# Spatial bias of a gated mixing layer: from matmul rows to a VectorE addition in PSUM and a 33rd row

## The chip, the cores and the metric

The kernel runs on one NeuronCore of a Trainium2 chip. The metric is the device time of one execution in microseconds (us). Three runs of the kernel before took 1558.85, 1560.71 and 1560.59 us, median 1560.59 us.

## The reference, cut to what matters

The program is one inference step of a two-layer decoder trunk: a prompt of 512 tokens and a sample of 8 sequences with 4 tokens each (32 tokens) go through a gated spatial-mixing layer and a feed-forward layer, then a sparse-attention layer and a second feed-forward layer. The change concerns the first layer only.

```
def chunk_gmlp(x, w_in, ln_g, ln_b, w_s, b_s, w_out):     # x: tokens x 1024
    uv = gelu(x @ w_in)                                   # 4096 columns
    u, v = uv[..., :2048], uv[..., 2048:]
    v = layernorm(v, ln_g, ln_b)
    # chunks of 128 tokens (prompt) or of 4 (sample), 8 groups of 256 channels
    sv[t, g, :] = sum over s <= t of w_s[g, t, s] * v[s, g, :]  +  b_s[g, t]
    return (u * sv) @ w_out, v
```

All data are float32. The spatial bias `b_s[g, t]` depends on the group and on the position in the chunk, not on the channel.

## The kernel before, in words

**Layout.** Activations are kept transposed: channels lie on the 128 partitions and the T = 544 tokens (512 of the prompt, then 32 of the sample) along the free axis. The large projections are computed as three float32r products (high by high, low by high, high by low part). Weights come in items of 256 output columns by 1024 rows (1 MB): the SP queue loads an item into `raw`, ScalarE writes its high part (`split`, line 1468), VectorE subtracts to get the low part (`split`, line 1964, 2.3 us), and TensorE multiplies (line 718, 96 products of 272 columns for one item, about 12.1 us).

**v.** The v half of the projection is computed first, with tokens on partitions, into `vt` (five tiles of 128 rows: four of the prompt, and one whose first 32 rows are the sample and whose other rows are set by GpSimd at the start). ScalarE applies gelu, VectorE gathers statistics, ScalarE normalises, 512 columns (two groups) at a time (`normalise`), and VectorE applies gain and bias of the layernorm (`finish`: five multiplications, line 2183, and five additions, line 2188, of 0.68 us each).

**u and the mixing.** Two halves c = 0, 1 with four quarters q each make eight groups g = 4c + q. For each group TensorE computes u (`mix_in`, line 718) into PSUM banks 0 to 3, and then the spatial product (`mix_spatial`) into banks 4 to 7. For each of the two channel tiles mt of a group, `mix_spatial` multiplies the four prompt chunks of `vt` by the masked spatial matrix `wsT` (line 912) into bank 4 + 2 mt, and the sample tile by a block-diagonal 32 x 32 matrix `bd` (line 914) into bank 5 + 2 mt. Ahead of these stand the **bias products**: `bsr` holds the biases of the eight groups as a high part in rows 0 to 7 and a low part in rows 32 to 39, and `pick` has ones in the two rows of the group. A product of the picked rows with `bsr` (line 905, 512 columns, and line 907, 32 columns, once for each mt) puts the bias on all partitions of the bank, and the spatial products accumulate on it.

**VectorE's order.** VectorE works strictly in the order in which its program is written. For a quarter it runs: `mix_scale` twice (line 2163: u from PSUM times the inverse deviation, which frees banks 0 to 3, semaphore `free[0]`), `split` of the next weight item but one, and `mix_multiply`: for each mt it waits for the spatial product and the gelu of u, multiplies 512 prompt columns (line 2172) and 32 sample columns (line 2173, which frees banks 4 to 7, `free[1]`), and stores u as a high and a low part (lines 2024, 2025). A `link(...)` makes VectorE wait for the end of the instruction before the next one. `finish(1)` stands between `mix_multiply(0, 0)` and `mix_multiply(0, 1)`, `finish(2)` ahead of the `mix_scale` of quarter (0, 2), and `finish(3)` ahead of the one of quarter (1, 0).

**Who waits for whom.** `mix_in` of the next group needs `free[0]`, `mix_spatial` needs `free[1]` of the group before and the `finish` of its own channels. Quarter (0, 1) is interleaved: its first `mix_in` half, then the spatial product of (0, 0) (`first_spatial`), then its second half. `first_spatial` also waits for `bd` (`x_evd`) and for the five instructions that make `pick` and `bsr` (`s_br`; lines 2201 to 2209). The bias rows come by two DMAs of 4 KB on the SP queue (line 581).

Of the kernel before, what the change touches and what calls it, by code (L numbers as in the profile page):

```python
# [14 lines left out]
P = 128  # L15
# [135 lines left out]
def build_program(nc, x_prompt, x_sample, cache_kv_cmp, cache_kv_slc, state_kv_win, page_table,  # L151
# [9 lines left out]
    def at(name, addr, shape, dt=F32):  # L161
        return nc.alloc_sbuf_tensor_at(name, shape, dt, offset=addr)

    def sem(name):
        return ctx.enter_context(nc.semaphore(name))
# [40 lines left out]
    bd = at("bd", A_X + 4096, [P, GA, TD])  # L206
    bsrow = at("bsrow", A_X + 5120, [40, P])
    bsr = at("bsr", A_X + 5632, [P, P], F32R)
    pick = at("pick", A_X + 6144, [P, GA], F32R)
    late = at("late", A_X, [P, C_LATE])  # L210
# [96 lines left out]
    x_tr, x_evd, x_eva = sem("x_transposed"), sem("x_stored_dve"), sem("x_stored_act")  # L307
    s_bd, s_bdw, s_br = sem("bd_product"), sem("wst_ready"), sem("bias_rows_ready")
    sq_ready, acc_ready, sum_done = sem("squares_ready"), sem("squares_added"), sem("squares_summed")
# [95 lines left out]
    def mix_half(c, q, spatial, mt):  # L405

        if c == 0 and q < 2:
            return 2 * at_mix[c][1] + (((1, 2), (3, 6)), ((4, 5), (7, 8)))[spatial][q][mt]
        return 2 * (at_mix[c][1] + 2 * q + spatial) + mt + 1
# [117 lines left out]
    def _(sp):  # L527
# [51 lines left out]
        sp.dma_start(early[:, :], c_early).then_inc(s_misc, 16)  # L579
        for g0 in (0, 32):  # L580
            sp.dma_start(bsrow[g0:g0 + GA, :], a_b_spatial[0]).then_inc(s_bias, 16)
        sp.dma_start(ptab[:, :], page_table.rearrange("(o b) g -> o (b g)", o=1)).then_inc(s_ptab, 16)
# [126 lines left out]
    def _(pe):  # L709
# [189 lines left out]
        def mix_spatial(c, q):  # L899
            g = 4 * c + q  # L900
            pe.wait_ge(v_fin, TT * (g // 2 + 1))
            row = pick[:, g:g + 1].to_broadcast([P, P])
            pe.wait_ge(free[1], 2 * (at_mix[c][2] + q) + 2)
            for mt in range(2):
                pe.matmul(PS[:, 4 + 2 * mt, :], row, bsr[:, :].unsqueeze(1).to_broadcast([P, QT, P]),
                          start=True, stop=False)
                pe.matmul(PS[:, 5 + 2 * mt, 0:TD], row, bsr[:, 0:TS].unsqueeze(1).to_broadcast([P, NB, TS]),
                          start=True, stop=False)
            for mt in range(2):
                f0 = g * CW + mt * P  # L910
                for ch in range(QT):
                    pe.matmul(PS[:, 4 + 2 * mt, ch * P:ch * P + P], vt[:, ch, f0:f0 + P], wsT[:, g, :],  # L912
                              start=False, stop=(ch == QT - 1))
                pe.matmul(PS[:, 5 + 2 * mt, 0:TD], vt[:, QT, f0:f0 + P], bd[:, g, :],
                          start=False, stop=True).then_inc(halves, 1)

        mix_in(0, 0, mid=spread_and_turn)
        diagonal_blocks()
        def first_spatial():
            pe.wait_ge(x_evd, TT + 1)  # L920
            pe.wait_ge(s_br, 5)
            mix_spatial(0, 0)
# [537 lines left out]
    def _(act):  # L1460
# [27 lines left out]

        def rows_evac(dst, func):
            def evac(i, s, unit, use):  # L1490
                c = bass.ds((2 * i + s) * CW, CW)
                act.wait_ge(halves, 2 * unit + 1)
                for t in range(QT):
                    ins = act.activation(dst[:, t, c], PS[:, 4 * s + t // 2, t % 2 * CW:t % 2 * CW + CW], func,
                                         scale=stats[:, C_RS + t:C_RS + t + 1])
                ins.then_inc(free[s], 1)
                act.wait_ge(halves, 2 * unit + 2)
                act.activation(dst[:, QT, c], PS[:, 4 * s + 3, 0:CW], func,
                               scale=stats[:, C_RS + QT:C_RS + TT]).then_inc(free[s], 1)
            return evac  # L1500
# [92 lines left out]
        act.wait_ge(f_ready, 1)  # L1593
        segment_few(at_v, 4, rows_evac(vt, ACT.Gelu_apprx_tanh), part_v, 0, False)

# [4 lines left out]
        def normalise(c):  # L1600

            for t in range(TT):
                v = vt[:, t, 512 * c:512 * c + 512]
                act.activation(v, v, ACT.Identity, bias=stats[:, 40 + t:41 + t],
                               scale=stats[:, 32 + t:33 + t]).then_inc(v_norm, 1)

# [351 lines left out]
    def _(dve):  # L1958
# [206 lines left out]
        def mix_multiply(c, q):  # L2165

            item, unit, use, up = at_mix[c]
            u = mix_gate(c, q)
            for mt in range(2):
                dve.wait_ge(halves, mix_half(c, q, 1, mt))  # L2170
                dve.wait_ge(g_act, up + 2 * q + mt + 1)
                link(dve.tensor_tensor(u[:, mt, 0:TP], u[:, mt, 0:TP], PS[:, 4 + 2 * mt, :], ALU.mult))
                dve.tensor_tensor(u[:, mt, TP:T], u[:, mt, TP:T], PS[:, 5 + 2 * mt, 0:TD],
                                  ALU.mult).then_inc(free[1], 1)
                dve.wait_ge(free[1], 2 * (use + q) + mt + 3)
                store(pair_of(c), 2 * q + mt, mt, u)

        def finish(c, mid=None):

            v = [vt[:, t, 512 * c:512 * c + 512] for t in range(TT)]  # L2180
            for t in range(TT):
                dve.wait_ge(v_norm, TT * c + t + 1)
                link.put(dve.tensor_tensor(v[t], v[t], ln_gb[:, 0, 512 * c:512 * c + 512], ALU.mult))
            link.settle()
            if mid is not None:
                mid()
            for t in range(TT):
                dve.tensor_tensor(v[t], v[t], ln_gb[:, 1, 512 * c:512 * c + 512], ALU.add).then_inc(v_fin, 1)

        mix_scale(0, 0, 0)  # L2190
        for n in range(2):
# [4 lines left out]
        finish(0, mid=lambda: mix_scale(0, 0, 1))  # L2196
        link(dve.memset(bd[:, :, :], 0.0))
        dve.wait_ge(s_bd, 1)
        dve.tensor_tensor(bd[0:TD, :, :], PS[0:TD, 6, 0:GA * TD].rearrange("p (g t) -> p g t", g=GA),
                          early[0:TD, C_BD:C_BD + TD].unsqueeze(1).to_broadcast([TD, GA, TD]), ALU.mult).then_inc(x_evd, 1)  # L2200
        dve.tensor_tensor(pick[:, :], ident[:, 0:GA], ident[:, 32:32 + GA], ALU.add).then_inc(s_br, 1)
        dve.memset(bsr[:, :].bitcast(F32), 0.0).then_inc(s_br, 1)
        dve.wait_ge(s_br, 2)
        dve.wait_ge(s_bias, 32)
        for g0 in (0, 32):
            dve.tensor_copy(bsr[g0:g0 + GA, :], bsrow[g0:g0 + GA, :]).then_inc(s_br, 1)
        dve.wait_ge(s_br, 4)
        rest = bsr[32:32 + GA, :]
        dve.tensor_tensor(rest, bsrow[32:32 + GA, :], rest.bitcast(F32), ALU.subtract).then_inc(s_br, 1)
        mix_scale(0, 1, 0)  # L2210
# [490 lines left out]
    def _(pool):  # L2701
        pool.memset(vt[:, QT, :], 0.0)
        def few_tokens(few, g):
# [76 lines left out]
```

## Time and profile before

| what | value |
|---|---|
| median of three runs | 1560.59 us (1558.85 to 1560.71) |
| the profiled execution: time, span of its trace | 1559.75 us, 1558.0 us |
| TensorE matmul busy | 1518.8 us (97%) |
| VectorE busy | 1053.3 us (68%) |
| ScalarE busy | 644.4 us (41%) |
| mean granted TensorE clock | 0.998 |
| mixing stage (u and spatial products) | about 122 to 244 us of the span |

The page lists, for each engine, busy time over the span. "Idle before" in a row is the time in which the engine had nothing to do just before the instruction, with the instruction that released it. The chain that ended last is followed back from the last instruction, at each step to what released it. PE is TensorE, PEld its weight loads, DVE VectorE, ACT ScalarE, POOL GpSimd, SP the engine whose queue issues the loads.

### The profile page before, as it was taken

What the parts mean: (1) busy time and instruction counts of PE and PEld (TensorE: products, weight loads), DVE (VectorE), ACT (ScalarE), POOL (GpSimd) and SP (SyncE); (2) the same over time, 40 slices, a digit from 0 to 9 for tenths busy, and PEclk for the clock granted to TensorE, in tenths of its full rate; (3) what the DMA queues carried; (4) which work ended last, traced back from release to release, by engine and by line L of the source; (5) the groups of instructions that cost most, each with busy time, mean ns of one, the idle gap of its engine ahead of it and who ended that gap; (6) DMA issues with size and microseconds to landing.
All of it is one profiled execution on the core that took longest, in us unless ns stands there. A gap on an engine that the chain in (4) does not pass through costs nothing.

```text
span 1558.0 us, 31091 instructions
## 1 busy us (share of the span) xinstructions
PE 1518.8 (97%) x12766; PEld 1437.3 (92%) x12766; DVE 1053.3 (68%) x1566; ACT 644.4 (41%) x1111; POOL 94.5 (6%) x155
## 2 busy tenths in 40 slices
PE   7999999999999999999999898998899999999998
PEld 6999999999999999999999766776699999999998
DVE  5337754358877869756256787877667969678952
ACT  6335321233323324335343667676553324333421
POOL 0000000000000000000000124553000000000000
PEclk9999999999999999999999999999999999999999
DMA  5248322232132323232325603104542222323231
GB/s 170 82 151 267 110 63 81 98 100 91 55 108 68 123 82 107 80 111 82 103 66 158 173 27 137 56 2 136 137 109 84 93 82 88 116 69 122 78 106 65
DMA packets 135819, 157.14 MB, mean 101 GB/s; under 512 B 11802, under 2 KB 119634, under 8 KB 135282
## 3 DMA queue, kind: packets, MB, share of 16 engines
q1 hardware_dynamic: 135618, 155.42, 31.7%
q8 instruction: 86, 1.41, 0.4%
q14 instruction: 35, 0.29, 0.1%
q10 hardware_dynamic: 80, 0.02, 0.0%
HBM read 149.58 MB, written 14.16 MB: 105 GB/s over the span
## 4 chain that ended last, share of the span: by engine, by line
PE 87%; DVE 7%; ACT 3%; issue 1%; DMA 1%; SPq 0%; POOL 0%; DVEq 0%; ACTq 0%
PE PS L718 40%; PE PS L957 21%; PE PS L748 10%; PE PS L1231 2%; PE PS L1246 2%; PE PS L1148 2%; PE PS L1203 1%; PE PS L755 1%; DVE wl L1964 1%; PE PS L1111 1%; PE PS L912 1%; PE PS L1214 1%; DMA cache<-in_state_kv_win 1%; PE PS L1356 0%; PE PS L1124 0%
## 5 line engine op out<-in xcount | busy, mean ns | idle before, releaser
L1468 ACT ACTIVATE wh<-raw 128x2048 fp32r<-128x2048 f32 (+2 forms) x90 | 143.5, 1594 | 227.1 <-PE PS L718 140.5
L1964 DVE TENSOR_TENSOR wl<-raw,wh 128x2048 fp32r<-128x2048 f32 (+2 forms) x90 | 170.2, 1891 | 58.3 <-ACT wh L1468 58.1
L2018 DVE TENSOR_TENSOR hT<-PS,hT 128x544 f32<-128x544 f32 (+1 forms) x104 | 75.1, 722 | 135.0 <-PE PS L718 134.4
L957 PE MATMUL PS<-opL,whA 128*128 128x272 f32 x512 | 148.5, 290 | 0.0
L957 PE MATMUL PS<-opH,whA 128*128 128x272 f32 x512 | 147.7, 288 | 0.3 <-DVE wlB L2271 0.3
L957 PE MATMUL PS<-opH,wlA 128*128 128x272 f32 x512 | 147.7, 288 | 0.0
L718 PE MATMUL PS<-act0h,wh 128*128 128x272 f32 x640 | 133.4, 290 | 0.4 <-DVE sg L2163 0.4
L718 PE MATMUL PS<-act0l,wh 128*128 128x272 f32 x640 | 132.3, 288 | 0.0
L718 PE MATMUL PS<-act0h,wl 128*128 128x272 f32 x640 | 132.3, 288 | 0.0
L748 PE MATMUL PS<-wh,act0h 128*128 128x256 f32 x448 | 128.4, 287 | 0.0
L748 PE MATMUL PS<-wh,act0l 128*128 128x256 f32 x448 | 126.3, 282 | 0.0
L748 PE MATMUL PS<-wl,act0h 128*128 128x256 f32 x448 | 126.3, 282 | 0.0
L957 PE MATMUL PS<-opL,whB 128*128 128x272 f32 x384 | 111.5, 290 | 0.0
L957 PE MATMUL PS<-opH,wlB 128*128 128x272 f32 x384 | 110.7, 288 | 0.0
L957 PE MATMUL PS<-opH,whB 128*128 128x272 f32 x384 | 110.6, 288 | 0.0
L718 PEld LDWEIGHTS PS<-act0h,wh 128*128 128x128 f32 x640 | 100.3, 188 | 0.7 <-issue 0.5
L718 PEld LDWEIGHTS PS<-act0l,wh 128*128 128x128 f32 x640 | 100.2, 188 | 0.0
L718 PEld LDWEIGHTS PS<-act0h,wl 128*128 128x128 f32 x640 | 100.2, 188 | 0.0
L957 PEld LDWEIGHTS PS<-opH,whA 128*128 128x128 f32 x512 | 96.6, 189 | 0.8 <-DVE wlB L2271 0.8
L957 PEld LDWEIGHTS PS<-opH,wlA 128*128 128x128 f32 x512 | 96.4, 188 | 0.0
L957 PEld LDWEIGHTS PS<-opL,whA 128*128 128x128 f32 x512 | 96.1, 188 | 0.0
L718 PE MATMUL PS<-f1h,wl 128*128 128x272 f32 x448 | 92.7, 288 | 0.0
(399 smaller groups left out, 3882.1 us busy)
## 6 DMA issues: line engine op xcount, KB each, us to landing
raw<-in_ffn_w_gate SPq DMA_DIRECT2D x44, 512.0 KB
raw<-in_ffn_w_up SPq DMA_DIRECT2D x44, 512.0 KB
raw<-in_a_w_in SPq DMA_DIRECT2D x32, 512.0 KB
raw<-in_ffn_w_down SPq DMA_DIRECT2D x64, 256.0 KB
raw<-in_a_w_out SPq DMA_DIRECT2D x16, 512.0 KB
crows<-in_cache_kv_cmp SPq DMA_DIRECT2D x32, 256.0 KB, 3.0
cache<-in_state_kv_win SPq DMA_DIRECT2D x8, 1024.0 KB, 7.4
out_kv_win_sample<-in_state_kv_win SPq DMA_DIRECT2D x8, 1016.0 KB
```

The source lines that it names most:

```text
L718: mm = pe.matmul(PS[:, 4 * ps + 2 * mt + h, 0:HALF], W[:, rs, k, mt * P:mt * P + P], Xp[:, k * T + h * HALF:k * T + h * HALF + HALF], star ...
L748: mm = pe.matmul(PS[:, 4 * ps + t // 2, t % 2 * CW:t % 2 * CW + CW], Xp[:, a:a + P], W[:, rs, k, :], start=(k == 0 and W is wh and Xp is x ...
L755: mm = pe.matmul(PS[c:c + 32, 4 * r + 2, 0:CW], few[:, k, :], raw[:, r, k, :], start=(k < 4), stop=(k >= 4))
L912: pe.matmul(PS[:, 4 + 2 * mt, ch * P:ch * P + P], vt[:, ch, f0:f0 + P], wsT[:, g, :], start=False, stop=(ch == QT - 1))
L957: mm = pe.matmul(PS[:, bank, 0:HALF], w, X[:, x, k, :], start=(k == 0 and not last and X is opH), stop=(k == 3 and last))
L1111: tr = pe.transpose(PS[:, 2 * (m % 2) + p, pg * P:pg * P + P], rows, ident)
L1148: mm = pe.matmul(PS[:, 4 + y % 2, 0:n], W2[:, y % 2, l, :], x[:, :, l, :], start=(l == 0), stop=(l == 7))
L1231: tr = pe.transpose(PS[:, 5 + n % 3, c0 + kt * P:c0 + kt * P + P], probs_at(v, g2)[:, kt * P:kt * P + P], ident)
L1246: mm = pe.matmul(PS[64 * g2:64 * g2 + 64, 4, 0:P], kvtok[:, kt, c0:c0 + HD], turned_at(v, g2)[:, kt * P:kt * P + P], start=(br == 0 and kt ...
L1468: act.activation(wh[:, rs, 0:kn, :], raw[:, rs, 0:kn, :], ACT.Copy).then_inc(w_hi, 1)
L1964: dve.tensor_tensor(wl[:, rs, 0:kn, :], raw[:, rs, 0:kn, :], wh[:, rs, 0:kn, :].bitcast(F32), ALU.subtract).then_inc(w_ready, 1)
L2018: dve.tensor_tensor(h, psum_u(s, mt), h, ALU.add).then_inc(free[s], 1)
```

## The change

The biases no longer pass through TensorE as products. Each part:

- **Products.** The four bias products of each `mix_spatial` (lines 905 and 907) are gone; the spatial products write their banks instead of accumulating.
- **Prompt.** The biases of all groups are loaded to all 128 partitions (`biasb`, 512 KB by one broadcast DMA, in memory that holds the last tiles of an operand of the second half later). In `mix_multiply`, ahead of each multiplication with the spatial product, VectorE adds the 128 biases of the group to the 4 x 128 columns in PSUM, in place, and waits for the end of it (`link`).
- **Sample.** Row 32 of `bd` holds the bias of the group and position, once for each sequence, and row 32 of the sample's `vt` tile is 1.0 (GpSimd sets the rows to 1.0 instead of 0.0). To leave row 32 alone, ScalarE and VectorE now work on the first 32 rows of this tile. VectorE writes the row of `bd` before it masks the blocks.
- **Setup.** `pick`, `bsr`, their five instructions and the semaphore `s_br` are gone.

```
@@ shared memory
-    bsrow = at("bsrow", A_X + 5120, [40, P])
-    bsr = at("bsr", A_X + 5632, [P, P], F32R)
-    pick = at("pick", A_X + 6144, [P, GA], F32R)
+    bsrow = at("bsrow", A_X + 5120, [40, GA, TS])
+    biasb = at("biasb", A_P2 + 30720, [P, GA, P])
@@ SP queue
-        for g0 in (0, 32):
-            sp.dma_start(bsrow[g0:g0 + GA, :], a_b_spatial[0]).then_inc(s_bias, 16)
+        sp.dma_start(bsrow[32:33, :, :], a_b_spatial[:, :, 0:TS]).then_inc(s_bias, 16)
+        sp.dma_start(biasb[:, :, :].rearrange("p g t -> p (g t)"),
+                     a_b_spatial.rearrange("o g t -> o (g t)").to_broadcast([P, GA * P])).then_inc(s_bias, 16)
@@ TensorE, mix_spatial
-            row = pick[:, g:g + 1].to_broadcast([P, P])
             pe.wait_ge(free[1], 2 * (at_mix[c][2] + q) + 2)
-            for mt in range(2):
-                pe.matmul(PS[:, 4 + 2 * mt, :], row, bsr[:, :].unsqueeze(1).to_broadcast([P, QT, P]),
-                          start=True, stop=False)
-                pe.matmul(PS[:, 5 + 2 * mt, 0:TD], row, bsr[:, 0:TS].unsqueeze(1).to_broadcast([P, NB, TS]),
-                          start=True, stop=False)
...
-                              start=False, stop=(ch == QT - 1))
+                              start=True, stop=True)
                 pe.matmul(PS[:, 5 + 2 * mt, 0:TD], vt[:, QT, f0:f0 + P], bd[:, g, :],
-                          start=False, stop=True).then_inc(halves, 1)
+                          start=True, stop=True).then_inc(halves, 1)
@@ TensorE, first_spatial
-            pe.wait_ge(s_br, 5)
@@ ScalarE, rows_evac (m = TD for v) and normalise
-                act.activation(dst[:, QT, c], PS[:, 4 * s + 3, 0:CW], func,
-                               scale=stats[:, C_RS + QT:C_RS + TT]).then_inc(free[s], 1)
+                act.activation(dst[0:m, QT, c], PS[0:m, 4 * s + 3, 0:CW], func,
+                               scale=stats[0:m, C_RS + QT:C_RS + TT]).then_inc(free[s], 1)
...
-                v = vt[:, t, 512 * c:512 * c + 512]
+                m = P if t < QT else TD
+                v = vt[0:m, t, 512 * c:512 * c + 512]
@@ VectorE, mix_multiply
+                bias = biasb[:, 4 * c + q, :].unsqueeze(1).to_broadcast([P, QT, P])
+                wide = PS[:, 4 + 2 * mt, :].rearrange("p (c t) -> p c t", c=QT)
                 dve.wait_ge(halves, mix_half(c, q, 1, mt))
+                link(dve.tensor_tensor(wide, wide, bias, ALU.add))
                 dve.wait_ge(g_act, up + 2 * q + mt + 1)
                 link(dve.tensor_tensor(u[:, mt, 0:TP], u[:, mt, 0:TP], PS[:, 4 + 2 * mt, :], ALU.mult))
@@ VectorE, finish: the fifth tile's operands have 32 rows instead of 128
@@ VectorE, setup after finish(0)
         link(dve.memset(bd[:, :, :], 0.0))
+        dve.wait_ge(s_bias, 32)
+        link.put(dve.tensor_copy(bd[32:33, :, :].rearrange("o g (b t) -> o g b t", b=NB),
+                                 bsrow[32:33, :, :].unsqueeze(2).to_broadcast([1, GA, NB, TS])))
+        link.settle()
         dve.wait_ge(s_bd, 1)
         dve.tensor_tensor(bd[0:TD, :, :], ...).then_inc(x_evd, 1)
-        dve.tensor_tensor(pick[:, :], ident[:, 0:GA], ident[:, 32:32 + GA], ALU.add).then_inc(s_br, 1)
-        dve.memset(bsr[:, :].bitcast(F32), 0.0).then_inc(s_br, 1)
-        dve.wait_ge(s_br, 2)
-        dve.wait_ge(s_bias, 32)
-        for g0 in (0, 32):
-            dve.tensor_copy(bsr[g0:g0 + GA, :], bsrow[g0:g0 + GA, :]).then_inc(s_br, 1)
-        dve.wait_ge(s_br, 4)
-        rest = bsr[32:32 + GA, :]
-        dve.tensor_tensor(rest, bsrow[32:32 + GA, :], rest.bitcast(F32), ALU.subtract).then_inc(s_br, 1)
@@ GpSimd
-        pool.memset(vt[:, QT, :], 0.0)
+        pool.memset(vt[:, QT, :], 1.0)
```

## Rows read from the trace of the kernel before

**Rows 1.** The page: busy time by engine, and the chain that ended last.
```profile
PE 1518.8 (97%) x12766; PEld 1437.3 (92%) x12766; DVE 1053.3 (68%) x1566; ACT 644.4 (41%) x1111; POOL 94.5 (6%) x155
...
PE 87%; DVE 7%; ACT 3%; issue 1%; DMA 1%; SPq 0%; POOL 0%; DVEq 0%; ACTq 0%
```

**Rows 2.** Busy time in two stretches: us, PE, PEld, DVE, ACT, POOL (instructions), PEclk, DMA, GB/s.
```profile
142.00:154.00 12.00, 12.00 (x101) 11.83 (x99) 11.34 (x18) 1.53 (x4) 0.00 (x0) 1.00 1.02 327
154.00:170.00 16.00, 15.58 (x126) 15.41 (x126) 15.73 (x25) 5.89 (x7) 0.00 (x0) 1.00 0.46 157
```

**Rows 3.** The chain that ended last, 90 to 262 us: start, us, what.
```profile
142.42 0.04 DVE sg L2163
...
168.70 0.65 DVE sg L2163
```

**Rows 4.** Timeline of PE, third mixing product: start, us, what, count, idle before.
```profile
166.06 0.40 PE L905 MATMUL PS<-bsr,pick 128*128 128x512 f32 x1
...
166.66 1.14 PE L912 MATMUL PS<-wsT,vt 128*128 128x128 f32 x8
...
168.75 0.31 PE L914 MATMUL PS<-bd,vt 128*128 128x32 f32 x2
169.48 0.49 PE L718 MATMUL PS<-act0h,wh 128*128 128x272 f32 x2 [0.42 <-DVE sg L2163]
```

**Rows 5.** Timeline of PE, after the product of quarter (1,0).
```profile
199.38 0.50 PE L718 MATMUL PS<-act0h,wh 128*128 128x272 f32 x2
```

**Rows 6.** Timeline of DVE through the mixing stage.
```profile
140.28 0.41 DVE L2199 TENSOR_TENSOR bd<-PS,early 32x256 f32<-32x256 f32 x1
...
142.42 0.73 DVE L2163 TENSOR_TENSOR sg<-PS,rsb 128x544 f32<-128x544 f32 x1 [0.70 <-PE PS L718]
...
161.13 0.19 DVE L2173 TENSOR_TENSOR sg<-sg,PS 128x32 f32<-128x32 f32 x1
...
168.62 1.35 DVE L2163 TENSOR_TENSOR sg<-PS,rsb 128x544 f32<-128x544 f32 x2
...
181.83 0.72 DVE L2163 TENSOR_TENSOR sg<-PS,rsb 128x544 f32<-128x544 f32 x1 [2.29 <-PE PS L718]
...
197.55 1.35 DVE L2163 TENSOR_TENSOR sg<-PS,rsb 128x544 f32<-128x544 f32 x2
```

**Rows 7.** The picked-row product with 512 columns: ns min/median/max, first and last start.
```profile
L905 PE MATMUL PS<-bsr,pick x16: 387/435/481, 142.2 to 241.6; 128*128 128x512 f32 x16
```

**Rows 8.** DVE group that adds into PSUM in place: busy, mean ns, idle before.
```profile
L2594 DVE TENSOR_TENSOR PS<-PS,late 128x512 f32<-128x512 f32 x16 | 11.2, 700 | 3.5 <-PE PS L1214 3.5
```

**Rows 9.** Timeline of DVE, one such add and what waits for it.
```profile
1020.56 0.70 DVE L2594 TENSOR_TENSOR PS<-PS,late 128x512 f32<-128x512 f32 x1 [0.39 <-PE PS L1214]
1021.29 1.22 DVE L2595 TENSOR_REDUCE hstn<-PS 128x4 f32<-128x1024 f32 x1
```

**Rows 10.** Busy time and granted clock in three late stretches, columns as in rows 2.
```profile
1113.30:1116.60 3.30, 0.57 (x13) 0.14 (x1) 0.95 (x5) 2.83 (x14) 0.00 (x0) 1.00 0.13 24
1116.70:1120.00 3.30, 3.25 (x27) 2.68 (x31) 1.85 (x5) 0.81 (x3) 0.00 (x0) 0.50 0.00 0
...
1082.60:1085.90 3.30, 1.69 (x16) 1.20 (x20) 2.77 (x9) 3.28 (x13) 0.00 (x0) 1.00 0.00 0
```

**Rows 11.** Timeline of PE: two pairs of one product, before and after 1120.1 us.
```profile
1119.30 0.42 PE L1335 MATMUL PS<-spare,PTd 128*32 128x128 f32 x1
...
1119.50 0.42 PE L1335 MATMUL PS<-spare,PTd 128*32 128x128 f32 x1
...
1120.24 0.27 PE L1335 MATMUL PS<-spare,PTd 128*32 128x128 f32 x1
...
1120.35 0.27 PE L1335 MATMUL PS<-spare,PTd 128*32 128x128 f32 x1
```

**Rows 12.** Timeline of the SP queue: DMA issues before the mixing weights.
```profile
84.80 0.94 SPq L581 DMA_DIRECT2D bsrow<-in_a_b_spatial  x2
...
97.44 0.41 SPq L532 DMA_DIRECT2D raw<-in_a_w_in  x1
```

More of the change, by code:

```diff
@@ L307, in build_program @@
     x_tr, x_evd, x_eva = sem("x_transposed"), sem("x_stored_dve"), sem("x_stored_act")
-    s_bd, s_bdw, s_br = sem("bd_product"), sem("wst_ready"), sem("bias_rows_ready")
+    s_bd, s_bdw = sem("bd_product"), sem("wst_ready")
     sq_ready, acc_ready, sum_done = sem("squares_ready"), sem("squares_added"), sem("squares_summed")
@@ L1487, in partials, with rows_evac @@
             act.activation(part[0][:, s, :], PS[:, 4 * s + 2, 0:CW], ACT.Copy).then_inc(f_hi, 1)
-        def rows_evac(dst, func):
+        def rows_evac(dst, func, m=P):
             def evac(i, s, unit, use):
@@ L1593, in _ @@
         act.wait_ge(f_ready, 1)
-        segment_few(at_v, 4, rows_evac(vt, ACT.Gelu_apprx_tanh), part_v, 0, False)
+        segment_few(at_v, 4, rows_evac(vt, ACT.Gelu_apprx_tanh, TD), part_v, 0, False)
         act.wait_ge(v_var, 1)
@@ L1602, in normalise @@
             for t in range(TT):
-                v = vt[:, t, 512 * c:512 * c + 512]
-                act.activation(v, v, ACT.Identity, bias=stats[:, 40 + t:41 + t],
-                               scale=stats[:, 32 + t:33 + t]).then_inc(v_norm, 1)
+                m = P if t < QT else TD
+                v = vt[0:m, t, 512 * c:512 * c + 512]
+                act.activation(v, v, ACT.Identity, bias=stats[0:m, 40 + t:41 + t],
+                               scale=stats[0:m, 32 + t:33 + t]).then_inc(v_norm, 1)
         normalise(0)
@@ L2178, in finish @@
         def finish(c, mid=None):
-            v = [vt[:, t, 512 * c:512 * c + 512] for t in range(TT)]
+            m = [P] * QT + [TD]
+            v = [vt[0:m[t], t, 512 * c:512 * c + 512] for t in range(TT)]
             for t in range(TT):
                 dve.wait_ge(v_norm, TT * c + t + 1)
-                link.put(dve.tensor_tensor(v[t], v[t], ln_gb[:, 0, 512 * c:512 * c + 512], ALU.mult))
+                link.put(dve.tensor_tensor(v[t], v[t], ln_gb[0:m[t], 0, 512 * c:512 * c + 512], ALU.mult))
             link.settle()
@@ L2187, in finish @@
             for t in range(TT):
-                dve.tensor_tensor(v[t], v[t], ln_gb[:, 1, 512 * c:512 * c + 512], ALU.add).then_inc(v_fin, 1)
+                dve.tensor_tensor(v[t], v[t], ln_gb[0:m[t], 1, 512 * c:512 * c + 512], ALU.add).then_inc(v_fin, 1)
         mix_scale(0, 0, 0)
```

## The prediction, made before the changed kernel ran

> **What bounds the kernel now.** I read the page first: TensorE is busy for 1518.8 us, 97% of the span, and makes up 87% of the chain that ended last [rows 1]. By that average any work taken from TensorE is a gain and VectorE, at 68%, has room. The average doesn't decide here. The second view is busy time by stretch: from 142 to 154 us VectorE is busy for 11.34 of 12.00 us, from 154 to 170 for 15.73 of 16.00 [rows 2]. In this one part of the mixing stage it is as full as TensorE. The third view, the chain, shows why it matters: from 142.42 to 168.70 us, between one `mix_scale` and a later one, the chain runs through VectorE [rows 3], 26 us of queued work with no wait on TensorE in it (`split`, `mix_multiply`, `finish(1)`, `split`, `mix_multiply`, `finish(2)`). The fourth is TensorE's timeline at its end: the product of quarter (0,2) ends at 168.75 + 0.31 = 169.06, and the next `mix_in`, of quarter (0,3), starts at 169.48 after 0.42 us of idleness, released by the `mix_scale` on VectorE [rows 4]. So VectorE is already the later of the two there, and the change gives it more to do and TensorE less. Elsewhere in the mixing stage TensorE is the bound: VectorE waits 2.29 us for it at 181.83 [rows 6].
>
> **What the change removes.** For each group the bias products take TensorE from 166.06 to 166.66, 0.60 us [rows 4]. With 16 of the wide ones [rows 7], two for each group, that is 8 x 0.60 = 4.8 us. This would be the gain if TensorE were the bound throughout.
>
> **What it adds on VectorE.** There are 16 additions of 128x512, in place in PSUM with one operand broadcast from SBUF. The kernel has that form in its attention stage: 700 ns [rows 8], and from its start to that of an instruction that waits for its end 1021.29 - 1020.56 = 0.73 us [rows 9]. I take 0.735 us. The bounds are 0.64 us (as if the next instruction did not wait) and 0.80 us (a worse overlap at the semaphore); the row is of the same shape, so I stay by it. It is 1.47 us for each group.
>
> **Where it lies on the path, first place.** Two groups' `mix_multiply`, hence four additions, lie between 142.42 and 168.62. The start at 142.42 is set by TensorE (VectorE waited 0.70 us for it) [rows 6] and doesn't move: the first bias product comes after that half. So the `mix_scale` of (0,2) moves by 4 x 0.735 = **2.94 us**, from 168.62 to 171.56, and `mix_in` of (0,3), which starts 169.48 - 168.62 = 0.86 us after it, to 172.42. TensorE meanwhile has three groups' bias products less, 1.8 us, and is through at 169.06 - 1.8 = 167.26. It then stands for 5.15 us. The wait before it, of the product of (0,2) for `free[1]`, stays short of deciding: the second multiplication of (0,1) ends at 161.13 + 0.19 + 2.94 = 164.26, and TensorE gets there at 166.06 - 1.2 = 164.86 [rows 4, 6], with 0.6 us to spare.
>
> **Second place.** From here I count from TensorE again, since VectorE waits for the end of `mix_in` of (0,3) (181.83, then 2.94 us later) [rows 6]. `mix_multiply` of (0,3), with 1.47 us more, and `finish(3)` stand ahead of the `mix_scale` of (1,0), which begins at 197.55 before [rows 6] and at 197.55 + 2.94 + 1.47 = 201.96 after. `mix_in` of (1,1) follows 0.86 us later, at 202.82. Before, it started at 199.38 [rows 5] with VectorE 0.97 us early; TensorE, with two bias groups less, would be ready at 199.38 + 2.94 - 1.2 = 201.12. It stands for 1.7 us, and the shift grows to 202.82 - 199.38 = **3.44 us**. The products of (0,3) and (1,0) are thus spared for nothing.
>
> **Third.** After that there is no `finish`, VectorE has gaps of several us in each quarter, and TensorE is the bound: the bias products of (1,1), (1,2) and (1,3) come off the path, -1.8 us. What is left after the mixing stage is 3.44 - 1.8 = **+1.64 us**. Later stages depend on their predecessors throughout, so I carry it to the end.
>
> **Edits that I cost at nothing.** The row of `bd` (one partition, 256 elements, after a wait for the DMA) is written ahead of the masking at 140.28, which took 0.41 us [rows 6]; another such operation would put the end at 141.1, ahead of the 142.2 at which TensorE asks for it [rows 7] and the 142.42 of `mix_scale`. Without this cover it would cost its 0.4 us. The five setup instructions that go stood in the same cover, so they bring nothing. The 512 KB broadcast takes the place of a 4 KB DMA issued at 84.80, and the next weight load on that queue is issued at 97.44 [rows 12], when TensorE has let go of a buffer; the bias is first needed at 140.28. Twelve us of queue and 43 us of landing cover it; if they did not, `first_spatial` would start late by what is missing. Working on 32 rows instead of 128 shortens nothing: duration goes with elements per row, as with the 0.41 us for 32x256 [rows 6]. The ones of GpSimd cost what the zeros cost.
>
> **The clock.** The pause of 5.15 us has a price of its own. In the stretch from 1113.30 to 1116.60 TensorE was busy for 0.57 of 3.30 us, and the next 3.30 us were granted 0.50, the lower level of 1.2 GHz [rows 10]. There one product followed its like after 1119.50 - 1119.30 = 0.20 us, later after 1120.35 - 1120.24 = 0.11 us [rows 11], so 45% of the work is lost. A stretch of that length at the lower level costs between nothing (if it falls inside the pause) and 3.30 x 0.45 = 1.5 us. In the case of before nearly all of it fell on work (3.25 us busy [rows 10]); here a part may fall into the longer pause, so I take **1.2 us**. The second pause, 1.7 us, is like the stretch from 1082.60, where TensorE was busy for 1.69 of 3.30 us and the clock stayed at 1.00 [rows 10]; I cost it at nothing. The Trainium skill has the rule too (TensorE: Matmul & The Clock Gate, section "HAM oscillation — how this bites in real kernels"): a wait between bursts of matmuls throws the clock back to 1.2 GHz, so that the next burst starts cold. By that rule the first pause costs its 1.2 us and the change ends 2.8 us later; if only the row at 1082.60 held, 1.6 us later.
>
> **Sum.** 2.94 + 0.50 - 1.8 + 1.2 = +2.8 us on the profiled execution of 1559.75 us (span 1558.0 and 1.75 around it), which gives 1562.6. This execution lies 0.84 us under the median of 1560.59; on the median the same difference gives **1563.4 us**. About 0.2%, 3.1 us, is what a measurement of this kernel can tell from no change, so my forecast is "within 0.2%", on its upper edge.
>
> **Rivals.**
> (a) The clock doesn't fall after the pause: +1.6 us, 1562.2. For it speaks that a half-busy stretch left the clock alone [rows 10]; against it that this pause is longer than any in the trace after the first load.
> (b) The clock falls at both pauses, and the first drop lies on work throughout: 1.64 + 1.5 + 1.5 = +4.6 us, 1565.2, slower. The place is `mix_in` of (0,3) and of (1,1); it decides when the second pause is long enough, and there I have a single row against it [rows 10]. With the first drop whole and the second half inside work it passes 3.1 us already.
> (c) The addition costs more than the row: six of them are on the path (four, then two), so with 0.80 us instead of 0.735 it is 0.4 us more; with the drop, 1563.8. It passes 3.1 us from 0.79 us on.
> (d) TensorE is the bound and the additions hide: -4.8 us, 1555.8, faster. The page's shares speak for it [rows 1], the 0.42 us of idleness and the chain against it [rows 3, 4].
>
> **How the numbers follow.** One drop as costed 0.50, (a) 0.22, (b) 0.15, (c) 0.09, (d) 0.04. Of the first about a third lies over 3.1 us, since the drop may cost 1.5 us and the runs of before differ by 1.9 us; of (a) a twentieth; (b) all and (c) most. Slower: 0.17 + 0.01 + 0.15 + 0.07 = 0.40. Faster is (d), 0.04, and 0.56 is left for within 0.2%. The range leaves out (d) and the tails: from (a) less 1.2 us of spread, 1561.0, to (b) and a little, 1565.4.
>
> **What would show it.** Right: VectorE's in-place additions of 0.70 us, 16 of them; no idleness of VectorE between 142.4 and 172; `mix_in` of (0,3) at about 172.4 after some 5 us of TensorE idleness, released by `mix_scale`; a second pause of some 1.7 us near 201; granted clock of 0.50 for some 3 us near 172; the next `mix_in` after the last product about 1.6 us later than before, plus what the clock costs. Wrong: no pause there, or one much shorter (then VectorE wasn't the bound); additions far from 0.70 us; a wait for the bias DMA at 140; a difference that arises after the mixing stage.

## The result, and the profile after

The changed kernel takes 1564.60 us (median of 8 runs, 1562.95 to 1567.16), the kernel before 1560.36 us in the 8 runs beside them (1558.33 to 1560.76). The ratio is 1.0029, 95% interval 1.0020 to 1.0037: slower by about 4.2 us. The range of the prediction (1561.0 to 1565.4) holds it; the likeliest class, within 0.2%, does not.

Busy time by engine and the chain that ended last, in the page of the changed kernel (compare [rows 1]):

```profile
PE 1515.6 (97%) x12734; PEld 1435.1 (92%) x12734; DVE 1063.8 (68%) x1578; ACT 644.3 (41%) x1111; POOL 95.0 (6%) x155
...
PE 88%; DVE 8%; ACT 2%; issue 1%; DMA 0%; POOL 0%; DVEq 0%; SPq 0%; ACTq 0%
```

TensorE has 3.2 us less to do and VectorE 10.5 us more. Neither number tells the outcome, so on to the place. For the whole study I measure the **mixing stage** from the first transposition of the spatial weights to the first product of the output projection. These are the two marks in TensorE's timeline of the kernel before, with the start of the bias product of quarter (0,3) between them:

```profile
128.52 1.04 PE L884 MATMUL PS<-cst,wsraw 128*128 128x128 f32 x8
...
181.63 0.39 PE L905 MATMUL PS<-bsr,pick 128*128 128x512 f32 x1
...
244.16 0.50 PE L718 MATMUL PS<-act1h,wh 128*128 128x272 f32 x2
```

The stage lasts 244.16 - 128.52 = 115.64 us, and `mix_in` of (0,3), 169.48 [rows 4] to 181.63, lasts 12.15 us. TensorE's timeline of the changed kernel:

```profile
127.76 1.04 PE L884 MATMUL PS<-cst,wsraw 128*128 128x128 f32 x8
...
165.94 0.31 PE L908 MATMUL PS<-bd,vt 128*128 128x32 f32 x2
171.60 0.79 PE L718 MATMUL PS<-act0h,wh 128*128 128x272 f32 x2 [5.36 <-DVE sg L2157]
172.19 0.65 PE L718 MATMUL PS<-act0l,wh 128*128 128x272 f32 x2
172.64 0.66 PE L718 MATMUL PS<-act0h,wl 128*128 128x272 f32 x2
...
185.64 1.05 PE L906 MATMUL PS<-wsT,vt 128*128 128x128 f32 x8
...
203.86 0.49 PE L718 MATMUL PS<-act0h,wh 128*128 128x272 f32 x2 [1.68 <-DVE sg L2157]
...
246.56 0.50 PE L718 MATMUL PS<-act1h,wh 128*128 128x272 f32 x2
```

The stage lasts 246.56 - 127.76 = 118.80 us, **3.16 us more**. (This trace began 0.76 us quicker, so positions are compared from the first mark.) `mix_in` of (0,3) starts 43.84 us behind the mark, before 40.96: +2.88 us. TensorE stood for 5.36 us there and for 1.68 us ahead of `mix_in` of (1,1), each time released by a `mix_scale` (DVE sg). And the product between the pauses lasts 185.64 - 171.60 = 14.04 us in place of 12.15. Its pairs of matmuls follow each other after 0.45 us (172.19, 172.64), where it is 0.25 us at full clock (204.19 and 204.44 in the same trace). Granted clock by stretch (columns as in [rows 2]):

```profile
142.00:154.00 12.00, 12.00 (x102) 12.00 (x101) 11.69 (x19) 0.70 (x2) 0.00 (x0) 1.00 1.06 348
...
169.00:171.60 2.60, 0.00 (x0) 0.03 (x1) 2.60 (x6) 0.11 (x1) 0.00 (x0) 0.50 0.00 0
171.60:175.70 4.10, 4.10 (x18) 4.10 (x19) 1.57 (x2) 2.98 (x3) 0.00 (x0) 0.50 0.00 0
175.80:179.00 3.20, 3.20 (x27) 3.20 (x27) 3.06 (x6) 0.00 (x0) 0.00 (x0) 1.00 0.21 43
```

PEclk, the last but two of the columns, is 0.50 (the level of 1.2 GHz) from 169.0 to 175.7 us: first for the rest of the pause, then for 4.2 us of work. From 175.8 it is 1.00 again. VectorE from 142 to 154 is busy for 11.69 of 12.00 us (11.34 before). Its timeline:

```profile
139.46 0.28 DVE L2197 COPY bd<-bsrow 1x256 f32<-1x256 f32 x1
139.78 0.41 DVE L2201 TENSOR_TENSOR bd<-PS,early 32x256 f32<-32x256 f32 x1
141.66 0.72 DVE L2157 TENSOR_TENSOR sg<-PS,rsb 128x544 f32<-128x544 f32 x1 [1.48 <-PE PS L718]
...
144.50 0.69 DVE L2167 TENSOR_TENSOR PS<-PS,biasb 128x512 f32<-128x512 f32 x1
145.23 0.69 DVE L2169 TENSOR_TENSOR sg<-sg,PS 128x512 f32<-128x512 f32 x1
...
163.28 0.19 DVE L2170 TENSOR_TENSOR sg<-sg,PS 128x32 f32<-128x32 f32 x1
...
170.75 1.34 DVE L2157 TENSOR_TENSOR sg<-PS,rsb 128x544 f32<-128x544 f32 x2
```

The row of `bd` (139.46) and its mask (139.78) are done at 140.2, the second `mix_scale` waits for TensorE until 141.66, and from there VectorE runs without a pause to the `mix_scale` at 170.75. An addition is 144.50 to 145.23 with the wait for its end, 0.73 us. `mix_multiply` of (0,1) starts its last product at 163.28; its store and `finish(2)` fill the time up to 170.75. All sixteen additions:

```profile
L2167 DVE TENSOR_TENSOR PS<-PS,biasb x16: 680/692/693, 144.5 to 252.9; 128x512 f32<-128x512 f32 x16
```

The median, 692 ns, is 8 ns below the row it was priced from [rows 8].

The spans differ by 1561.7 - 1558.0 = 3.7 us: -0.76 ahead of the stage, +3.16 in it, and +1.68 in the attention stage, which experiment 5 explains; the rest, -0.3 to -0.4, is behind the last matmul.

### The profile page after: what moved, and what is told of

Read it like the earlier page. It is cut to its first block, busy times and chain, and to the rows that moved or that the text cites. A ratio compares the mean times of both kernels' runs of the same rounds, so it can differ in the third digit from the quotient of the medians.

```text
span 1561.7 us, 31038 instructions
## 1 busy us (share of the span) xinstructions
PE 1515.6 (97%) x12734; PEld 1435.1 (92%) x12734; DVE 1063.8 (68%) x1578; ACT 644.3 (41%) x1111; POOL 95.0 (6%) x155
## 4 chain that ended last, share of the span: by engine, by line
PE 88%; DVE 8%; ACT 2%; issue 1%; DMA 0%; POOL 0%; DVEq 0%; SPq 0%; ACTq 0%
PE PS L718 40%; PE PS L950 21%; PE PS L748 11%; PE PS L1224 2%; PE PS L1239 2%; PE PS L1141 2%; PE PS L1196 1%; PE PS L755 1%; PE PS L1104 1%; DVE wl L1958 1%; PE PS L1207 1%; DVE vt L2181 1%; PE PS L1281 1%; DVE vt L2186 0%; PE PS L1296 0%
```

## The experiments

Stage is the length between the two marks, minus the 115.64 us of before. The column "clock" is what `mix_in` behind a pause took beyond its length of before (12.15 us for (0,3), 12.1 for (1,1)), and the last but one is the stage without it. Ratios are against the kernel before, with their 95% intervals.

| kernel | pauses of TensorE, us | stage | clock | stage without it | ratio |
|---|---|---|---|---|---|
| changed | 5.36, 1.68 | +3.16 | 1.89 | +1.27 | 1.0029 [1.0020, 1.0037] |
| changed, again | 5.35, 1.68 | +5.49 | 2.70 + 1.52 | +1.27 | 1.0026 [1.0017, 1.0036] |
| pause filled | 0.60, 1.68 | +1.27 | 0 | +1.27 | 1.0005 [0.9996, 1.0014] |
| no additions | 2.43, 0.21 | -1.66 | 1.48 | -3.14 | 0.9991 [0.9982, 1.0000] |
| no first additions | 2.42, 1.68 | -1.74 | 0 | -1.74 | 0.9993 [0.9984, 1.0002] |
| before plus additions | 3.36, 0.33 | +5.85 | 2.45 | +3.40 | 1.0033 [1.0021, 1.0046] |
| sample row only | 1.03 | -1.27 | 0 | -1.27 | 0.9990 [0.9981, 0.9999] |
| half and half | 1.0 | -3.11 | 0 | -3.11 | 0.9984 [0.9975, 0.9993] |
| scale inside finish | 2.36 | -2.09 | 1.46 | -3.55 | 0.9974 [0.9965, 0.9983] |
| mixed, reordered | none | -5.22 | 0 | -5.22 | 0.9967 [0.9955, 0.9979] |
| before, reordered | none | -0.65 | 0 | -0.65 | 0.9991 [0.9982, 1.0000] |

**1. No additions at all.**

```
-                link(dve.tensor_tensor(wide, wide, bias, ALU.add))
```

> The changed kernel without any of the 16 additions (the prompt's spatial bias is left out; the sample's stays). Theory (VectorE's order sets the start of mix_in of quarters (0,3) and (1,1)): mix_in of (0,3) starts when it did before, after a pause of 0.42 + 3 x 0.69 = 2.5 us, mix_in of (1,1) 0.97 us earlier than before after a pause of 0.4 us, and the last three groups save 3 x 0.69 us. Against the kernel before: -3.0 us, and up to 1.5 us of that lost if the 2.5 us pause drops the clock. Rival (TensorE is the bound everywhere, the additions cost by touching PSUM): all eight bias products count, 8 x 0.69 = -5.5 us, and no pause over 0.5 us.

TensorE's timeline:

```profile
169.05 0.49 PE L718 MATMUL PS<-act0h,wh 128*128 128x272 f32 x2 [2.43 <-DVE sg L2157]
...
182.68 1.05 PE L906 MATMUL PS<-wsT,vt 128*128 128x128 f32 x8
...
199.43 0.49 PE L718 MATMUL PS<-act0h,wh 128*128 128x272 f32 x2 [0.21 <-DVE sg L2157]
```

`mix_in` of (0,3) starts 169.05 - 128.14 (the first mark in this trace) = 40.91 us behind the mark, as before (40.96), though TensorE was ready 2.43 us sooner: three groups' bias products were spared for nothing. It then took 13.63 us instead of 12.15, with the granted clock at 0.50 from 170.2 to 173.6 us: the clock. Without that the stage is 3.14 us shorter, where the theory had 3.0 and the rival 5.5. So even with additions that cost nothing, taking the products from TensorE would have been worth some 3 us and not 5.5.

**2. No additions for quarters (0,0) and (0,1).**

```
-                link(dve.tensor_tensor(wide, wide, bias, ALU.add))
+                if c or q >= 2:
+                    link(dve.tensor_tensor(wide, wide, bias, ALU.add))
```

> The changed kernel without the additions of quarters (0,0) and (0,1) only (their prompt bias is left out). Theory: only the additions ahead of a finish on the path count. mix_in of (0,3) starts as before (pause 2.5 us instead of 5.4), mix_in of (1,1) 0.5 us later than before after 1.7 us of pause, then 3 x 0.69 us are saved: -1.6 us against the kernel before, up to 1.5 us worse if the clock drops. Against the changed kernel that is 3 to 6 us less for 4 additions of 0.73 us = 2.9 us. Rival (each addition costs alike wherever it stands): a quarter of the additions is gone, so a quarter of what all additions cost.

```profile
168.46 0.49 PE L718 MATMUL PS<-act0h,wh 128*128 128x272 f32 x2 [2.42 <-DVE sg L2157]
...
198.76 0.49 PE L718 MATMUL PS<-act0h,wh 128*128 128x272 f32 x2 [1.68 <-DVE sg L2157]
```

The pauses are 2.42 and 1.68 us, as computed, and the clock over this part of the stage:

```profile
164.00:175.00 11.00, 8.58 (x71) 8.49 (x71) 8.40 (x11) 3.09 (x3) 0.00 (x0) 1.00 0.00 0
```

It stayed at 1.00 after a pause as long as that of experiment 1. The stage is 1.74 us shorter than before (theory 1.6). Against the changed kernel without its clock term (+1.27) that is 3.0 us for four additions, 0.75 us each; twelve others were left in place. All sixteen are worth 1.27 + 3.14 = 4.41 us (experiment 1), of which a quarter would be 1.1. The rival is out: what an addition costs depends on where it stands.

**3. The pause filled with idle products.**

```
+                if g == 2 and mt == 1:
+                    for _ in range(11):
+                        pe.matmul(PS[:, 7, 64:320], ident, cst[:, 0:256], start=True, stop=True)
                 pe.matmul(PS[:, 5 + 2 * mt, 0:TD], vt[:, QT, f0:f0 + P], bd[:, g, :],
```

> The changed kernel with 11 idle float32 products of 256 columns on TensorE ahead of the last sample product of group 2, into columns of the bank that nobody reads, about 4.7 us of work where TensorE stood for 5.4 us. Theory (the drop of the clock after the pause costs 1.9 us): no 0.50 near 169 to 176 us, mix_in of (0,3) takes 12.15 us again instead of 14.04, and the time is 1.3 to 1.9 us below the changed kernel's, though TensorE has more to do. Rival (the clock is not what costs, or the lower level comes from something else than the pause): no change, or a loss by what the idle products overrun.

```profile
166.44 4.91 PE L910 MATMUL PS<-cst 128*128 128x256 f32 x22
...
172.09 0.49 PE L718 MATMUL PS<-act0h,wh 128*128 128x272 f32 x2 [0.60 <-DVE sg L2160]
```

The idle products (L910) take the place of the pause and leave 0.60 us of it. The granted clock over them and over `mix_in` of (0,3):

```profile
166.40:171.20 4.80, 4.80 (x25) 4.23 (x25) 4.77 (x8) 0.00 (x0) 0.00 (x0) 1.00 0.00 0
172.00:184.00 12.00, 11.91 (x95) 11.94 (x96) 8.80 (x13) 3.43 (x4) 0.00 (x0) 1.00 0.27 89
```

No lower level, `mix_in` of (0,3) as long as before, and the stage 1.27 us longer than before instead of 3.16. TensorE does 4.9 us more work, and `mix_in` of (0,3) starts 43.83 us behind the first mark, as in the changed kernel (43.84): VectorE was not held up or helped, so the difference in the stage is the clock. The rival is out. It was not the luck of one trace either: the mean granted clock was 0.994 to 0.997 in all 11 runs of this kernel and 0.990 to 0.993 in all 18 of the changed one. The ratio falls from 1.0029 to 1.0005, 3.7 us, more than the 1.3 to 1.9 expected; in the traces 1.89 us of it lie in the mixing stage and 1.7 in the attention stage (experiment 5).

**4. The sample's row alone.** The prompt's bias goes through the wide product as before, the sample's through row 32 of `bd`.

```
+                for mt in range(2):
+                    pe.matmul(PS[:, 4 + 2 * mt, :], row, bsr[:, :].unsqueeze(1).to_broadcast([P, QT, P]),
+                              start=True, stop=False)
...
-                link(dve.tensor_tensor(wide, wide, bias, ALU.add))
+                if not True:
+                    link(dve.tensor_tensor(wide, wide, bias, ALU.add))
```

> The sample's part of the change alone: row 32 of the block matrix for the sample, the prompt's bias by the picked-row product of 512 columns as before, no additions (the broadcast is still loaded, unused). Theory: the narrow products take about 0.02 to 0.05 us each between wide ones, so nothing over 0.5 us in all, and the setup is longer by one copy of 0.3 us, which may delay the first spatial product by 0.1 us: within 0.6 us of the kernel before. Rival (the bias DMA or the longer setup costs): over 1 us slower, with a wait near 140 us.

The expectation (within 0.6 us) was missed: the stage is 1.27 us shorter. TensorE's timeline of one group:

```profile
180.91 0.63 PE L912 MATMUL PS<-bsr,pick 128*128 128x512 f32 x2
181.37 1.05 PE L917 MATMUL PS<-wsT,vt 128*128 128x128 f32 x8
...
183.52 0.50 PE L723 MATMUL PS<-act0h,wh 128*128 128x272 f32 x2
```

A group takes 183.52 - 180.91 = 2.61 us, where it took 184.46 - 181.63 = 2.83 us before (184.46 is the start of the `mix_in` that follows). The two narrow products of 32 columns cost 0.22 us together. In TensorE's timeline of before a narrow one starts 0.03 us ahead of its successor and looks free; what it costs shows at its neighbours: two wide ones in a row are through after 181.37 - 180.91 = 0.46 us, with narrow ones between them after 0.60, and the eight spatial products behind them take 0.89 us instead of 0.98. Five groups on the path make 1.1 of the 1.27 us. The same group takes 187.78 - 185.64 = 2.14 us in the changed kernel, so the whole bias of a group was worth 2.83 - 2.14 = 0.69 us, not the 0.60 us between the first product and the first spatial one.

**5. The clock and the stages in a second trace of the changed kernel.**

> The changed kernel once more, for its clock and stages in a second trace. Theory: mix_in of (0,3) again 40.96 + 2.9 us after the turned spatial weights, after a pause of 5.4 us, a drop of the clock behind it in the next product of 96 in every trace, though of another length than before (cost 0.7 to 1.9 us): mixing stage 2.0 to 3.2 us longer than the kernel before's 115.64 us; the difference in the attention stage, 1.7 us in the first trace, comes out differently, since it goes with where the half clock falls there. Rival (the attention stage is slower for a reason of the change): 1.7 us there again with the clock in the same place.

```profile
171.53 0.79 PE L718 MATMUL PS<-act0h,wh 128*128 128x272 f32 x2 [5.35 <-DVE sg L2157]
...
186.38 1.05 PE L906 MATMUL PS<-wsT,vt 128*128 128x128 f32 x8
...
204.60 0.49 PE L718 MATMUL PS<-act0h,wh 128*128 128x272 f32 x2 [1.68 <-DVE sg L2157]
```

```profile
171.50:177.60 6.10, 6.07 (x27) 6.10 (x28) 3.54 (x4) 3.00 (x3) 0.00 (x0) 0.50 0.00 0
177.80:186.00 8.20, 8.20 (x67) 8.20 (x67) 5.00 (x10) 0.66 (x1) 0.00 (x0) 1.00 0.39 131
...
205.10:208.30 3.20, 3.20 (x16) 3.20 (x16) 0.69 (x1) 2.48 (x3) 0.00 (x0) 0.50 0.19 41
```

The pauses are the same to 0.01 us, the clock is not: 0.50 over 6.1 us of work in `mix_in` of (0,3) (6.2 us with the edges of the windows), which takes 14.85 us (+2.70), and again after the second pause, for another 1.52 us. That the clock falls at both pauses is the rival (b) of the prediction, in this execution. The stage is 5.49 us longer, above the 2.0 to 3.2 I expected, and without the clock 1.27, as in the first trace.

The attention stage did not come out as expected: it is 1.7 us longer again. From the second mark to the first output product of the attention layer it lasts 878.17 us before and 879.85 in both traces of the changed kernel. But the kernel before with another order on VectorE has 880.29 and the one with only the sample's row 880.73, while the kernel before with all additions has 878.09 and the mixed one below 878.07. The difference goes with no part of the change. It goes with the clock. In the kernel before:

```profile
857.30:860.60 3.30, 2.08 (x18) 1.87 (x18) 3.23 (x5) 3.26 (x9) 0.00 (x0) 1.00 0.70 178
860.70:864.00 3.30, 2.69 (x15) 2.62 (x14) 3.19 (x9) 0.61 (x2) 1.30 (x3) 0.50 0.85 238
```

In the changed kernel, first trace:

```profile
868.80:872.00 3.20, 3.20 (x15) 3.20 (x14) 1.41 (x3) 1.18 (x2) 0.00 (x0) 0.50 0.73 229
```

The lower level comes here in all twelve traces, but not over the same work: 617 to 620 us behind the second mark before, 622 to 625 in the changed kernel. In the six traces in which it reaches 625 us or more the stage lasts 879.85 to 880.73 us (both of the changed kernel and experiments 2, 4 and 7 among them, and the kernel before in the other order); in the six in which it is over by 621 us it lasts 878.05 to 878.54. So the reason in the expectation holds, and its forecast failed because the level covered the same work in both traces, 622 to 625 us.

**6. The kernel before plus additions of zeros.**

```
+        pool.memset(biasb[:, :, :], 0.0).then_inc(s_bias, 16)
...
+                link(dve.tensor_tensor(wide, wide, bias, ALU.add))
```

> The kernel before with 16 additions of zeros in PSUM in the place of the changed kernel's, and all products on TensorE kept. Theory: mix_in of (0,3) 2.9 us later after a pause of 0.42 + 2.94 = 3.4 us, mix_in of (1,1) another 0.5 us later after a pause of 0.5 us, nothing saved: mixing stage 3.4 us longer than before, and 1.5 us more where the clock drops after the pause: 3.4 to 4.9 us slower in all. Rival (an addition costs its 0.73 us wherever it stands): 16 x 0.73 = 11.7 us. Rival (the additions hide): no change.

```profile
173.61 0.79 PE L719 MATMUL PS<-act0h,wh 128*128 128x272 f32 x2 [3.36 <-DVE sg L2164]
...
188.21 0.39 PE L906 MATMUL PS<-bsr,pick 128*128 128x512 f32 x1
...
206.45 0.49 PE L719 MATMUL PS<-act0h,wh 128*128 128x272 f32 x2 [0.33 <-DVE sg L2164]
```

`mix_in` of (0,3) starts 173.61 - 129.72 (first mark) = 43.89 us behind the mark, +2.93; `mix_in` of (1,1) 0.49 us later again when the clock is taken out. `mix_in` of (0,3) took 188.21 - 173.61 = 14.60 us, 2.45 more. Of sixteen additions with 11.7 us of work 3.40 us reach the end, as computed. The clock took 2.45 us instead of my 1.5 at most, since it was low for longer than in the row of the prediction:

```profile
173.60:178.90 5.30, 5.29 (x23) 5.30 (x24) 2.78 (x3) 2.98 (x3) 0.00 (x0) 0.50 0.00 0
```

By the medians the kernel is 4.9 us slower than before (1565.67 against 1560.73), the upper end of what I expected.

**7. Where the additions stand: half and half.** Wide products for the first half (c = 0), additions for the second.

```
+            rows = (c == 0)
...
+                if not (c == 0):
+                    link(dve.tensor_tensor(wide, wide, bias, ALU.add))
```

> Prompt bias of the four groups of the first half by the wide picked-row product on TensorE as before, of the second half by VectorE's additions; the sample's by row 32 throughout. Theory: no addition stands ahead of a finish, so mix_in of (0,3) starts as before with a pause of about 1 us, mix_in of (1,1) 0.22 + 0.69 = 0.9 us earlier, and three groups more save 0.69 us each: mixing stage 3.0 us shorter than before (115.64 us from the turned spatial weights to the first product of the output projection), no drop of the clock, about 3 us less in all. Rival (additions slow TensorE or a later stage wherever they stand): clearly less than half of that gain.

```profile
169.69 0.49 PE L723 MATMUL PS<-act0h,wh 128*128 128x272 f32 x2 [1.03 <-DVE sg L2169]
```

The stage is 3.11 us shorter (theory 3.0), with this one pause and no lower clock, and the kernel is faster than before: 1558.51 us against 1561.21 in the runs beside it. Eight of the additions are in it and cost nothing. The rival is out.

**8. Another order on VectorE.**

```
+                def scale(c=c, q=q):
+                    for mt in range(2):
+                        mix_scale(c, q, mt)
                 if q % 2 == 0 and 2 * c + q // 2 + 1 < 4:
-                    finish(2 * c + q // 2 + 1)
-                for mt in range(2):
-                    mix_scale(c, q, mt)
+                    finish(2 * c + q // 2 + 1, mid=scale)
+                else:
+                    scale()
```

> The changed kernel with VectorE's order altered: the two mix_scale of quarters (0,2) and (1,0) stand between the multiplications and the additions of the finish, not behind it, 3.09 us earlier. Theory (it is the order on VectorE that makes the additions cost): mix_in of (0,3) starts at 0.15 us before where it did before the change, after a pause of 2.2 us, mix_in of (1,1) is no longer held by VectorE, so all of groups (0,3) to (1,3) save 0.69 us: mixing stage 3.6 us shorter than before, or 2.1 us if the clock drops for one stretch. Rival (VectorE's throughput is the bound, not its order): another wait takes the place of the one removed and the stage stays longer than before.

```profile
169.58 0.49 PE L718 MATMUL PS<-act0h,wh 128*128 128x272 f32 x2 [2.36 <-DVE sg L2157]
...
183.19 1.05 PE L906 MATMUL PS<-wsT,vt 128*128 128x128 f32 x8
```

All sixteen additions of the bias are still there, and the kernel takes 1556.71 us, less than the kernel before in the runs beside it (1561.21; ratio 0.9974, where the changed kernel has 1.0029). The first pause is 2.36 us (the clock fell behind it: 13.61 us for 12.15), the second is gone. The stage is 2.09 us shorter than before, as expected for one drop of the clock (2.1). Without the clock the order is worth 1.27 + 3.55 = 4.8 us in the stage. The two ratios are 0.55% apart, 8.6 us; of the rest the traces put 0.4 us on the clock in this stage and 1.8 on the attention stage (878.05 us here), and some 1.6 us are not placed. The rival is out.

The same order in the kernel before:

> The kernel before with only the order on VectorE altered as above. Theory: it had 0.42 us of idleness to win and no more, since TensorE was the bound elsewhere: mixing stage 0.4 us shorter. Rival: the order alone brings what the runs with it gain, over 2 us.

The stage is 0.65 us shorter: the 0.42 us of idleness, 0.17 us by which the next product now starts before the modelled end of the last (169.08 against 168.94 + 0.31), and 0.06 us of the restart. The order alone brings little; with the change it turns a loss into a gain.

**9. Both together.** Quarters (0,0) and (0,1) by wide products, six groups by additions, the new order.

```
+            rows = (c == 0 and q < 2)
...
+                    finish(2 * c + q // 2 + 1, mid=scale)
```

> Both together: quarters (0,0) and (0,1) keep the wide picked-row product, all others use additions, the sample uses row 32, and mix_scale of (0,2) and (1,0) stands inside the finish. Theory: TensorE is the bound throughout the stage, so it saves the 0.42 us of idleness, 0.23 us for each of two groups and 0.69 us for each of six: 5.0 us less in the mixing stage, no pause over 0.2 us, no drop of the clock, about 5 us less in all. Rival: a new wait (spatial product of (0,3) for the banks, or the weights' low part) gives back 1 us or more.

TensorE's timeline at the two places of the pauses, and busy time over the stage:

```profile
167.46 0.31 PE L919 MATMUL PS<-bd,vt 128*128 128x32 f32 x2
167.60 0.50 PE L723 MATMUL PS<-act0h,wh 128*128 128x272 f32 x2
...
195.92 0.31 PE L919 MATMUL PS<-bd,vt 128*128 128x32 f32 x2
196.07 0.50 PE L723 MATMUL PS<-act0h,wh 128*128 128x272 f32 x2
```

```profile
142.00:240.00 98.00, 98.00 (x800) 97.83 (x799) 77.61 (x117) 28.81 (x31) 0.00 (x0) 1.00 0.38 121
```

TensorE is busy for 98.00 of 98.00 us. The stage is 5.22 us shorter than before (theory 5.0), and the kernel takes 1555.19 us against 1561.21: ratio 0.9967. It has the lowest median of the study, though its interval overlaps that of experiment 8.

## Why the prediction was right or wrong

**What bounds the kernel: right.** VectorE held `mix_in` of (0,3) and of (1,1) and nothing else in the stage. Experiments 1, 2 and 6 show each side of it: products taken away ahead of these places bring nothing, additions ahead of the first place cost in full, those ahead of the second what exceeds VectorE's lead there, and the others nothing.

**Removed products: size off.** "0.60 us" for a group was read from the start of the first bias product to that of the first spatial one. The group as a whole is 0.69 us shorter. The three groups that count give 42.70 us from `mix_in` of (1,1) to the second mark instead of 44.78 (246.56 - 203.86 and 244.16 - 199.38), -2.08 instead of -1.8.

**Additions: right.** 0.73 us instead of 0.735.

**First place: right.** +2.88 us for 2.94, a pause of 5.36 for 5.15 (the three groups spared 0.69 each).

**Second place: right.** +0.47 us for 0.50 (203.86 - 185.64 is 18.22 us, before 199.38 - 181.63 = 17.75), pause 1.68 for 1.7.

**Edits at nothing: right.** The setup was over at 140.2, 1.3 us before TensorE asks for it (its first spatial product starts at 141.46); no wait for the bias DMA appears in the stage.

**The clock: the term that was mis-sized.** "I take 1.2 us" and "costs between nothing and 1.5 us" assumed one stretch of 3.3 us at the lower level, as in the row it was read from [rows 10], and partly inside the pause. After the pause of 5.36 us began, the level was low for 6.8 us, 4.2 of them on work: 1.89 us lost in the first trace, 2.70 in the second, and there the second pause, which I "cost at nothing", took 1.52 more. Experiment 3 shows that this term exists and is caused by the pause; both traces of the changed kernel and experiment 6 that my upper bound was too small. The row that I priced the second pause by, a half-busy stretch with the clock at 1.00 behind it, was not the only one: the trace of before also has the stretch from 857.30 us, busier with 2.08 of 3.30 us, and the level was 0.50 behind it (experiment 5). The sum without the clock, +1.64, came out at +1.27, with 0.3 us from the bigger groups. With 1.9 to 4.2 us for the clock it is +3.2 to +5.5 in the stage, where I had +2.8. "Later stages depend on their predecessors throughout, so I carry it to the end" left out that the lower level can then fall on other work: 1.7 us in the attention stage of both traces. The sign of the argument stood; the class "within 0.2%" fell by the clock, since +1.27 with the 1.2 us of the prediction is +2.5, inside its boundary of 3.1. How the 4.2 us of the medians divide between the two stages is open, since the clock differs from execution to execution. That the range holds 1564.6 is in part luck: its upper end was set by two short drops in the mixing stage, and what came was longer ones and a shift in another stage.

The rule of the Trainium skill that I set beside it (TensorE: Matmul & The Clock Gate, section "HAM oscillation — how this bites in real kernels"), that pauses between bursts throw the clock back, agrees with what experiment 3 and the two traces of the changed kernel show. But a pause did not always do it: after 3.36, 2.43 and 2.36 us the clock fell, after 2.42 it didn't, after 1.68 it fell in one of four traces. No run shows what decides.

**Rivals.** (a) is out for this kernel's two traces. (b) happened in one of them, which is too few to judge its 0.15 by. (c) is out by the 692 ns and the 0.73 us. (d) is out by the pauses and by experiment 1.

## What to carry to other kernels

Before work is moved from a full engine to one with "room", look at the busy time of both in short stretches and at who released the full engine there; here an operation of 0.73 us cost its whole length in four places and nothing in eight others, and the same code in another order (`mix_scale` ahead of half of the `finish`) was worth 4.8 us of the stage before the clock is counted, enough to turn the loss into a gain. A pause that is put into a run of matmuls costs more than its length: price the clock with it, and over more than the shortest stretch seen in the trace. A change in one stage can also shift where the lower level falls in a later one (1.7 us here), so look at the granted clock before a difference there is put down to the change. And read the price of a small product from a kernel without it, or from the distance of its neighbours, not from its own row.

## What the runs showed of the hardware that I had not expected

A float32r product with 32 columns between products of 512 columns cost 0.11 us, though its successor started 0.03 us after it; its neighbours carried the time. The Trainium skill has start-to-start distances down to about 25 ns for products this narrow (TensorE: Matmul & The Clock Gate, section "Wait — 56ns, not 53.3ns?"). The distance behind the narrow product agrees (26 to 29 ns in the trace of before), but each cost four times that, and the measurement decides for this mix of shapes.

The lower clock level came for different lengths after the same pause: 4.2 us of work after 5.36 us of idleness, 6.2 us after 5.35, 5.4 us after 3.36. Two executions of one program with pauses equal to 0.01 us differ by 5.49 - 3.16 = 2.33 us in the stage for this reason, more than the stage gains in five of the seven kernels in the table that shorten it.
